# One layer with a mixture of experts: the transfers of w_down are issued from GpSimd's queue

**Profiler page.** The page is one execution under the profiler, slowest core; times in us unless marked ns, Lnnn a source line. Parts: engine busy times, 40 slices in busy tenths (PEclk is TensorE's granted clock), DMA queues, the critical chain, the costliest instruction groups (busy, mean ns, idle before and its releaser), DMA issues.

```text
span 1220.9 us, 13399 instructions
## 1 busy us (share of the span) xinstructions
PE 1130.5 (93%) x5299; PEld 494.8 (41%) x5299; DVE 238.8 (20%) x635; ACT 178.7 (15%) x361; POOL 1.1 (0%) x7
## 2 busy tenths in 40 slices
PE   6999999999999989899999999989898989898986
PEld 3777756643343424243434232323232323232321
DVE  1135523331111111111111111111111111111102
ACT  2315522310101101010101010101010101010101
POOL 0000000000000000000000000000000000000000
PEclk9999989999999999999999999999999999999999
DMA  9344153379999999999999999999999999999995
GB/s 350 122 167 179 70 207 147 108 307 410 409 410 409 410 409 410 390 410 409 410 409 410 409 410 409 410 410 410 410 410 410 410 410 409 410 409 410 409 409 225
DMA packets 111740, 431.86 MB, mean 354 GB/s; under 512 B 4765, under 2 KB 4938, under 8 KB 111722
## 3 DMA queue, kind: packets, MB, share of 16 engines
q1 hardware_dynamic: 111722, 431.62, 89.1%
HBM read 430.56 MB, written 1.05 MB: 354 GB/s over the span
## 4 chain that ended last, share of the span: by engine, by line
PE 47%; SPq 33%; DMA 14%; DVE 4%; issue 2%; ACT 0%; DVEq 0%; ACTq 0%
SPq L387 32%; PE bank L771 22%; DMA slots<-in_w_gate_up 14%; PE bank L482 13%; PE bank L742 2%; PE bank L784 2%; PE bank L466 2%; PE bank L720 1%; PE bank L505 1%; PE bank L658 1%; PE bank L669 1%; DVE work L1188 1%; DVE work L1186 1%; DVE work L1185 1%; PE bank L817 1%
## 5 line engine op out<-in xcount | busy, mean ns | idle before, releaser
L771 PE MATMUL bank<-slots,work 128*64 128x512 f32 x2304 | 518.1, 598 | 33.5 <-DMA slots<-in_w_gate_up 33.5
L771 PEld LDWEIGHTS bank<-slots,work 128*64 128x64 f32 x2304 | 160.0, 137 | 373.1 <-issue 305.0
L771 PE MATMUL bank<-mid,work 128*64 128x512 f32 x512 | 114.7, 595 | 13.1 <-DMA mid<-in_w_gate_up 13.1
L1176 DVE TENSOR_SCALAR work<-bank 128x512 f32<-128x512 f32 x32 | 22.1, 692 | 508.1 <-PE bank L771 508.1
L1185 DVE TENSOR_SCALAR work<-bank 128x512 f32<-128x512 f32 x32 | 22.1, 692 | 257.6 <-PE bank L771 257.6
L771 PEld LDWEIGHTS bank<-mid,work 128*64 128x64 f32 x512 | 35.2, 137 | 89.9 <-issue 62.8
L784 PE MATMUL bank<-work 64*128 64x512 f32 x264 | 70.2, 628 | 0.7 <-ACT work L1395 0.7
L720 PE MATMUL bank<-memo,aug 128*64 128x512 f32 x256 | 66.6, 598 | 0.0
L742 PE MATMUL bank<-work,xn 128*128 128x128 f32 x512 | 64.2, 280 | 0.6 <-DVE work L1127 0.6
L742 PEld LDWEIGHTS bank<-work,xn 128*128 128x128 f32 x512 | 61.3, 196 | 1.6 <-DVE work L1127 0.8
L1389 ACT ACTIVATE work<-work 128x512 f32<-128x512 f32 x32 | 20.1, 630 | 261.6 <-DVE work L1176 261.6
(11 more groups left out here) (188 smaller groups left out, 656.7 us busy)
## 6 DMA issues: line engine op xcount, KB each, us to landing
slots<-in_w_gate_up SPq DMA_DIRECT2D x80, 2048.0 KB, 23.4
slots<-in_w_down SPq DMA_DIRECT2D x64, 2048.0 KB, 23.4
mid<-in_w_gate_up SPq DMA_DIRECT2D x32, 2048.0 KB, 23.7
late<-in_w_gate_up SPq DMA_DIRECT2D x16, 2048.0 KB, 23.4
slots<-in_w_in SPq DMA_DIRECT2D x1, 4096.0 KB, 20.8
slots<-in_w_mem_kv SPq DMA_DIRECT2D x1, 4096.0 KB, 13.6
slots<-in_w_o SPq DMA_DIRECT2D x1, 4096.0 KB, 20.3
slots<-in_w_in SPq DMA_DIRECT2D x1, 2720.0 KB, 14.0
```

Of the source, the lines that this page charges most:

```text
L771: mm = nc.tensor.matmul(b[64 * n:64 * n + 64, :], lhsT(c), w[c // 4][:, c % 4, n * 512:(n + 1) * 512], start=(first and c == 0), stop=(c = ...
L1176: V.tensor_scalar(zg, bank[A_BANK][:, :], LIMIT, None, ALU.min).then_inc(gate_ready, 1)
```

**Starting point.**

| what | before |
|---|---|
| median of three runs | 1221.2 us (1219.58 to 1222.99) |
| profiled execution: span | 1220.9 us |
| PE busy | 1130.5 us (93%) |
| DVE, ACT, POOL busy | 238.8, 178.7, 1.1 us |
| moved by all transfers | 431.86 MB, mean 354 GB/s |
| queue of SyncE, share of 16 engines | 89.1% |
| w_down pieces: issues, median from issue to landing | 64, 23.4 us |
| PE idle before L771 (the expert matmuls) for a piece of slots / of mid | 33.5 / 13.1 us |
| chain that ended last, by engine | PE 47%, SPq 33%, DMA 14%, DVE 4% |

**Computes.**

```python
for e in range(N_EXPERTS):                      # 32; w_gate_up[e] 1024 x 2048, w_down[e] 1024 x 1024
    gu = t @ w_gate_up[e] + b_gate_up[e]
    gate = jnp.minimum(gu[:, :D_EXPERT], SWIGLU_LIMIT)
    up = jnp.clip(gu[:, D_EXPERT:], -SWIGLU_LIMIT, SWIGLU_LIMIT)
    act = gate * jax.nn.sigmoid(SWIGLU_ALPHA * gate) * (up + 1.0)
    y = y + gates[:, e:e + 1] * (act @ w_down[e] + b_down[e])
```

**Change tried.** The 64 transfers of w_down are issued by GpSimd. Its loop has the waits that SyncE had for these pieces; SyncE keeps gate and up in the order they had, without the waits for the down pieces between them. The first down piece is issued after the wait for the cross-attention that GpSimd already had, where SyncE issued it after the output projection.

```diff
--- before.py
+++ after.py
@@ -381,7 +381,6 @@
             load("w_mo", w_mo, dram("w_mem_o", "o (c p) n -> p (o c) n", p=P))
 
             w_gu = dram("w_gate_up", "o e (c p) n -> p (o e) c n", p=P)
-            w_dn = dram("w_down", "o e (c p) n -> p (o e) c n", p=P)
 
             def load_rows(dst, src, arrived):
                 sp.dma_start(dst, src.rearrange("p o c n -> p (o c) n")).then_inc(arrived, 16)
@@ -395,9 +394,6 @@
 
             def load_up(k, p, e):
                 load_rows(w_up[p][k], w_gu[:, bass.ds(e, 1), rows(k), D:2 * D], (up_loaded[p], up1_loaded)[k])
-
-            def load_down(k, e):
-                load_rows(w_down[k], w_dn[:, bass.ds(e, 1), rows(k), :], down_loaded[k])
 
             wait_filled(sp, "memkv", len(MEMKV_AT) - 1)
             load_gate(0, 0, 0)
@@ -407,13 +403,11 @@
             wait_filled(sp, "wo", 7)
             load("b_gu", bgu, dram("b_gate_up", "o e (q n) -> (o e q) n", q=4))
             load_up(1, 0, 0)
-            load_down(0, 0)
             wait_filled(sp, "mq", 3)
             load_up(0, 0, 0)
             wait_filled(sp, "cPV", MEM_HEADS - 1)
             load("b_down", bdown, dram("b_down", "o e n -> (o e) n"))
             wait_filled(sp, "mo", 3)
-            load_down(1, 0)
             load_gate(1, 1, 1)
             wait_filled(sp, "router", 0)
             load_up(0, 1, 1)
@@ -425,11 +419,9 @@
                 sp.nop(nofuse=True)
                 load_piece(*where)
 
-            def single_pieces(g, p, e):
+            def single_piece(g, p, e):
 
                 refill(up_full, g, load_up, 1, p, e)
-                refill(down_used, g, load_down, 0, e)
-                refill(down_full, g, load_down, 1, e)
 
             def double_pieces(g, p, e):
 
@@ -442,14 +434,14 @@
                 for p in range(2):
                     g = 2 * pair + p
                     double_pieces(g, p, (g + 2) & (E - 1))
-                    single_pieces(g + 1, 1 - p, (g + 1) & (E - 1))
+                    single_piece(g + 1, 1 - p, (g + 1) & (E - 1))
 
             with sp.Fori(AHEAD, more_pairs) as pair:
                 for p in range(2):
                     g = 2 * pair + p
-                    single_pieces(g + 1, 1 - p, (g + 1) & (E - 1))
+                    single_piece(g + 1, 1 - p, (g + 1) & (E - 1))
                     double_pieces(g, p, (g + 2) & (E - 1))
-            single_pieces(2 * more_pairs + 1, 1, E - 1)
+            single_piece(2 * more_pairs + 1, 1, E - 1)
             load("g_final", gfin, A["g_final"].partition_broadcast(P))
             for t in range(TT):
                 sp.wait_ge(out_ready, t + 1)
@@ -1222,6 +1214,32 @@
             nc.gpsimd.memset(back[:, 1, :], 0.0)
             nc.gpsimd.memset(res[:, 1, :], 0.0).then_inc(res_ready, 1)
 
+            w_dn = dram("w_down", "o e (c p) n -> p (o e) c n", p=P)
+
+            def load_down(k, e):
+                src = w_dn[:, bass.ds(e, 1), 4 * k:4 * k + 4, :]
+                pool.dma_start(w_down[k], src.rearrange("p o c n -> p (o c) n")).then_inc(down_loaded[k], 16)
+
+            load_down(0, 0)
+            wait_filled(pool, "mo", 3)
+            load_down(1, 0)
+            pool.wait_ge(rounds_ready, 1)
+            more_pairs = pool.value_load(nit[0:1, 0:1], min_val=E // 2 - 1, max_val=S // SEATS * E // 2 - 1)
+
+            def next_down(g, e):
+                pool.wait_ge(down_used, g)
+                pool.nop(nofuse=True)
+                load_down(0, e)
+                pool.wait_ge(down_full, g)
+                pool.nop(nofuse=True)
+                load_down(1, e)
+
+            with pool.Fori(0, more_pairs) as pair:
+                for p in range(2):
+                    g = 2 * pair + p
+                    next_down(g + 1, (g + 1) & (E - 1))
+            next_down(2 * more_pairs + 1, E - 1)
+
 
         @block.scalar
         def _(act):
```

**Effect.** Run time went up by 0.64%.

| | before | after |
|---|---|---|
| median | 1222.1 us (8 runs, 1219.58 to 1229.1) | 1231.26 us (8 runs, 1229.12 to 1236.2) |
| ratio | | 1.0064, 95% interval 1.0036 to 1.0093 |
| span of the profiled execution | 1220.9 us | 1229.6 us |
| mean granted TensorE clock, PE busy | 0.991, 1130.5 us | 0.974, 1139.3 us |
| late piece, median from issue to landing | 23.4 us | 32.2 us |

The kernel became 0.64% slower by the ratio; the medians lie 9.2 us apart. The experiments ran beside 31 and 23 runs of the kernel before, with medians of 1222.36 and 1221.79 us, and their ratios are to these. Of the 31, the run of 1219.45 us had a mean granted clock of 0.994 and the run of 1231.74 us one of 0.980; what comes first there, the clock or the time, no run tells.

The account below looks back on a forecast made before the run. The prediction took the kernel to be bound by its transfers, at 410 GB/s from 300 us on. It summed 1221.2 + 10.2 x 0.9 = 1230 us, the added term being the last up piece's delay; range 1210 to 1255 us.

Parts of the forecast that it names:

- The main cause: End of the stream: down pieces from their own queue share engines with gate and up pieces; last up piece 10.2 us later.
- That two queues neither raise nor lower the throughput: Middle of the kernel: still 410 GB/s with two queues, so the 183 refills still take 936 us.
- The rivals of 2% more or less than 410 GB/s: Whole stream: filled packet gaps give 1212 us, switching losses 1249 us; no chance each, only faster 0.18, slower 0.70.
- That the two queues divide the engines evenly: End: engines alternate queues by packet; both downs land by about 1197 us, last up piece about 1205; no row showed it.
- The step that placed and sized it: Last expert: two down pieces, asked for at 1176 us, delay the last up piece 10.2 us and everything behind it.
- nine tenths: Factor 0.9 on the 10.2 us delay of the last up piece at the end, in the sum to 1230 us.
- The term: End of the kernel: the last up piece's delay as added to the time, 10.2 x 0.9 us.
- the middle should keep its length: Middle: downs come earlier, gates and ups later, the sum of bytes is fixed; 936 us at 410 GB/s, no change.

**Why the prediction was right in its number, and where its steps failed.**

The forecast was 1230 us, slower, for a kernel that is bound by its transfers; measured were 1231.3 us against 1222.1. The main cause was the one named: once w_down's pieces have a queue of their own they overtake the second up piece that TensorE needs first, and where the stream of transfers ends this is not hidden. It is worth 5 to 6 us of the 9.2. The rest goes with a gap in the transfers that the prediction put at nothing. Two of the steps to the number missed, one too high and one too low, so that the number came out within 1.3 us is luck.

- **That two queues neither raise nor lower the throughput** held. From 520 to 1160 us both kernels moved 410 GB/s. The rivals of 2% more or less than 410 GB/s did not come.
- **That the two queues divide the engines evenly** held. From 1160 to 1174 us, when both had work, GpSimd's queue moved 2.89 MB and SyncE's 2.83 MB, and from 1192 to 1202 us each moved 2.03 MB. The Trainium skill, "DMA: Bandwidth & Descriptors" (Queues, rings and completion order; the prediction calls the page "DMA engines"), states that each engine takes turns between its queues, one packet from each; the measured halves agree.
- **The main cause, that down pieces overtake the up pieces and that this costs at the end,** held. With the down pieces of only the last two experts put back behind the up pieces in SyncE's queue, the time fell from 1231.3 to 1226.2 us. With only these four transfers moved to GpSimd in the old kernel, it rose from 1222.4 to 1228.6 us, although its transfers ended at the same time as before, about 1204.8 against 1204.6 us. So this is worth 5 to 6 us.
- **The step that placed and sized it failed.** The prediction let the last two down pieces delay the last up piece by 10.2 us, and took nine tenths of that without a row for the factor. With only the last expert's down pieces put back the kernel took 1230.8 us, no gain outside the scatter. The delay that counts comes an expert earlier: the second up piece of expert 30 was used at 1173.9 us instead of 1164.4. From there to the end every profile needs 52 to 57 us, and the last up piece itself cost a wait of only 1.8 us. Since expert 30 was late, its down buffers came free late, and the last two down pieces were issued at 1187 and 1191 us, not at 1176 us as the prediction assumed from the old trace. The term was 9.2 us and measured 5 to 6 us.
- **In the middle TensorE's lag is not yet a loss.** TensorE ran 9.4 us behind the old kernel at the down matmuls of expert 29 while the transfers ran at 410 GB/s. With the order mended at the end it was 8.1 us behind there, and 1.9 us behind at the last up half. So what the changed order costs at the end is the chance to make up the lag.
- **The step "the middle should keep its length" failed.** The sum of the bytes is fixed, but not the time in which nothing moves. When SyncE's loop switches its order after four pairs, the transfers stood still for 5.1 us, against 1.5 us before. With the order at the end mended, filling that gap with one gate piece brought 1226.2 us down to 1222.8 us, a ratio to the kernel before of 1.0004 (0.9982 to 1.0026). Filled alone, without the order mended, it gave 1232.4 us in runs that scatter over 12 us, so its 3.5 us is shown only together with the other edit. The profiles bear the sum out: the gap is 3.6 us longer and the first refill was issued 1.1 us earlier, which makes 2.5 us, and the transfers ended 2.7 us later (1207.3 against 1204.6). The spans differ by 8.7 us, which leaves some 6 us for the order at the end.
- **Why the gap grew is read from the traces and was not tested by itself.** From 263 to 500 us the changed kernel moved the same bytes per second (408 and 407 GB/s) but did 1062 matmuls instead of 1108. TensorE waited 3.9, 1.3 and 4.6 us for overtaken second up pieces between 380 and 480 us, so full pieces stood in the other buffers. At the switch few transfers were under way: SyncE's issue at 485.65 us took 0.37 us, where before the issues at 478 and 483 us took 4.7 us each. SyncE issued the next one only at 512.85 us. From 504 to 508 us GpSimd's queue alone moved anything, and from 510 to 514 us next to nothing moved.
- **The clock is not the cause of the difference, though its cost looks like it.** PE was busy 8.8 us longer at a mean clock of 0.974 instead of 0.991, and the spans differ by 8.7 us. But the kernel with the two places mended took 1222.8 us at a clock of 0.977. A slower matmul there mostly takes the place of waiting for transfers. That kernel also kept 60 of the 64 transfers with GpSimd, so a cost of each software transfer falls as well, to within the interval of 0.26%.

**What to carry to other kernels.**

In a kernel bound by its transfers one queue does more than feed the engines: it keeps the transfers in the order of need. The second queue here brought no bytes per second, as one already filled the engines (410 GB/s with either), and it let pieces that are needed late overtake those needed now. In the middle that cost no time that was measured; it was paid where the stream ends (5 to 6 us) and where SyncE's queue ran dry (a gap 3.6 us longer). To place such a cost, compare when the same piece is first used in the two kernels, forward to the end, and see where a kernel makes up a lag and where it does not; then look for slices under the plateau. Busy times and mean clocks, compared alone, pointed to the wrong cause.

**What the runs showed of the hardware.**

- Issuing a 2 MB transfer kept GpSimd 0.74 us, and 0.88 us the first time, whatever was under way. The same issue on SyncE took 0.37 us with a short queue, 4.7 us with a full one, and 9.7 us with a full one while GpSimd's queue took half of the engines (at 1160.33 us).
- Two queues with 2 MB transfers in 4 KB packets share the engines evenly: 2.89 and 2.83 MB from 1160 to 1174 us. GpSimd's queue alone also moved 410 GB/s (1.64 MB from 504 to 508 us).
- In the packets of the changed kernel's trace, a transfer on an empty queue moved its first packet 4.0 us after GpSimd's issue (at 494.42, 1154.74 and 1187.17 us) and 1.05 us after SyncE's (at 512.85 us).
- In the changed kernel TensorE's granted clock was 1.00 before the wait of 4.46 us that ended at 1173.88 us, and 0.50 from 1174 to 1176 us (1.2 instead of 2.4 GHz). The 16 matmuls after it took 5.05 us. After the wait of 1.76 us at 1203.78 us they took 3.65 us at a clock of 1.00. From 300 to 1150 us the matmuls of the experts waited for pieces 13 times, 41.4 us in all, with a longest of 4.6 us; in the kernel before 41 times, 39.7 us in all, longest 3.3. So a few long waits went with a lower mean clock (0.974 against 0.991) than many short ones of the same sum, and the lower clock had no measured effect on the time once the order and the gap were mended.
